# Interleaving the gate merge of a supertile with the next supertile's attention, in an eight-core hybrid decoder layer

### Which function is being tuned?

```python
h = x * (1 + ada[1]) + ada[0]
qn, qr, ckv, kr, u, bg, ga, gc = mixer_in(h, ...)          # one input projection
o = prompt_attention(qn, qr, ckv, kr, w_ukv)               # causal; or sample_attention over pages
cy = short_conv(full, conv_w, S)
# mixer_out:
y_a = o.reshape(B, T, N_HEADS * V_HEAD) @ w_oa
y_c = (b_g * conv_y) @ w_oc
m = sigmoid(g_a) * y_a + sigmoid(g_c) * y_c                # the "merge"; the gates are h @ w_g
mix = m @ w_o                                              # the out-projection
# finish:
x = layer_norm(ALPHA * x + g1 * mix, ln1_g, ln1_b)         # the normalisation
h2 = x * (1 + sc2) + sh2
f = (silu(h2 @ w_ff1) * (h2 @ w_ff3)) @ w_ff2
return layer_norm(ALPHA * x + g2 * f, ln2_g, ln2_b)
```

### Which lines change?

The supertiles of each prompt are taken from the longest (place 4) to the shortest. The merge is cut into 24 parts per supertile (eight pieces of gate, gate, products), and the parts of one supertile are spread over the attention steps of the next, on TensorE, ScalarE and VectorE alike; `oT` is read in SBUF, the merged rows go to memory as `mT_d`. The merge of the last supertile follows the attention. Out-projection and normalisation then go row tile by row tile (33 of them), the sample tile's merge between the first eight, and transposes of `h2` four rows behind. Buffers and weight loads are laid out anew: five groups of feed-forward weights are loaded after the attention, five more from row 8 on, and the last group and `w_f2` after all of `h2T` is stored.

```diff
+LAG = 4
-    heads = [(p, hh) for p in range(1, NS + 1) for hh in range(NH)]
+    order = [b * NST + q for b in range(PB) for q in range(NST, 0, -1)]
+    place = {p: i for i, p in enumerate(order)}
+    heads = [(p, hh) for p in order for hh in range(NH)]
...
+    def parts_at(k):
+        i = place[heads[blks[k][0]][0]]
+        if i == 0:
+            return []
+        a, k0, k1 = MERGES[i - 1], step0[i] + 4, step0[i + 1]
+        if k < k0:
+            return []
+        return [(a, i // 3, i % 3) for i in range(24 * (k - k0) // (k1 - k0), 24 * (k + 1 - k0) // (k1 - k0))]
+
+    def parts_after_row(n):
+        return [(NS, n, i) for i in range(3)] if n < 8 else []
...
 TensorE, attention step k
                     if i == maxrow_at(j) and j + 1 < len(heads):
                         maxrow(j + 1)
+                    for part in parts_at(k):
+                        merge(*part)
...
+            if part < 2:
+                o = open1("g", a, mc, part)
+                filled(mm(o[:, 0:n], lambda kc: w_g[:, kc, part * D + mc * 128:part * D + (mc + 1) * 128], lambda kc: hT2[:, kc, 0:n], 8))
+                return
+            if mc == 0:
+                if a == NS:
+                    h.wait_ge(oT_ld, 16)
+                else:
+                    h.wait_ge(*freed("oT", a + 1))
+            o = open2("yy", a, mc)
+            mm(o[:, 0:n], lambda kc: w_oa[:, kc, cc], lambda kc: oT[:, kc, 0:n], 4)
+            filled(mm(o[:, 512:512 + n], lambda kc: w_oc[:, kc, cc], lambda kc: cb2[:, kc, 0:n], 4))
...
 TensorE, behind the attention
-        sample_out()
-        for a in range(NS + 1):
-            merge(a)
-            out_proj(a)
+        for mc in range(8):
+            for part in range(3):
+                merge(LAST, mc, part)
+            if mc == 0:
+                sample_out()
+        for n in range(NROW):
+            out_row(n)
+            for part in parts_after_row(n):
+                merge(*part)
+            if n >= LAG:
+                h2_transposes(n - LAG)
...
 ScalarE, one TG buffer
+            h.wait_ge(*full("g", a, mc, part))
+            if m_no(a, mc) > 1:
+                h.wait_ge(m_rdy, m_no(a, mc) - 1)
+            after()
+            out(h.activation(out=TG[:, part, 0:n], in_=bank("g", a, mc, part)[:, 0:n], func=AF.Tanh, scale=0.5), "g", a, mc, part)
...
+        for n in range(NROW):
+            for part in parts_after_row(n):
+                merge(*part)
+            deviation(n)
+            if n >= 1:
+                normalise(n - 1)
+            if n >= LAG:
+                h2_out(n - LAG)
...
 VectorE
+            out(h.scalar_tensor_tensor(out=TG[:, :, 0:n], in0=TG[:, :, 0:n], scalar=1.0, in1=dbl("yy", a, mc).rearrange("p (g k) -> p g k", k=512)[:, :, 0:n],
+                                       op0=ALU.add, op1=ALU.mult), "yy", a, mc)
+            if c >= 2:
+                h.wait_ge(mT_st[c % 2], 16 * (c // 2))
+            after(1)
+            up(add(mTc[c % 2][:, 0:n], TG[:, 0, 0:n], TG[:, 1, 0:n]), m_rdy)
...
+        for n in range(NROW):
+            a, t = rows_of(n)
+            h.wait_ge(*full("wo", n))
...
+            out(h.scalar_tensor_tensor(out=tmp[:], in0=dbl("wo", n), scalar=0.5, in1=g1bc[:], op0=ALU.mult, op1=ALU.mult), "wo", n)
+            after(1)
+            up(h.scalar_tensor_tensor(out=R[t][:], in0=R[t][:], scalar=ALPHA, in1=tmp[:], op0=ALU.mult, op1=ALU.add))
+            stats(R[t], bst, mv[:, t, :], mv_rdy)
+            for part in parts_after_row(n):
+                merge(*part)
+            row_scale(n)
...
 GpSimd
+            step(h.tensor_tensor(out=ptmp[:], in0=R[t][:], in1=G2[:], op=ALU.mult))
+            if n >= 2:
+                h.wait_ge(*full("h2T", n - 2))
+            step(h.tensor_tensor(out=h2[n % 2][:], in0=ptmp[:], in1=B2[:], op=ALU.add), h2_rdy)
+            if n == 8:
+                h.wait_ge(*full("yy", NS, 7))
+                for g in range(NEARLY, NMID):
+                    ff_load(g)
...
+        for g in range(NMID, NFG):
+            ff_load(g)
         for k in range(11):
             h.dma_start(out=w_f2[:, 2 * k:2 * k + 2, :], in_=wd["w_ff2"].rearrange("(k p) n -> p k n", p=128)[:, 2 * k:2 * k + 2, :]).then_inc(f2_ld, 16)
```

More of the change, by code:

```diff
@@ L346, in group_a, with m_no, rows_of @@
         return a // NST if a < NS else PB
-    H2_LATE = {1 + 2 * t: (NS - 1, t) for t in range(TS)}
-    H2_LATE[9] = (NS, 0)
+    NROW = NS * TS + 1
+    MERGES = [p - 1 for p in order] + [NS]
+    LAST = MERGES[NS - 1]
+    H2_LATE = {1 + 2 * i: NROW - LAG + i for i in range(LAG)}
+    step0 = [blk_no[i * NH, 0] for i in range(NS)] + [len(blks)]
+    def m_no(a, mc):
+        return 8 * MERGES.index(a) + mc + 1
+    def parts_at(k):
[8 more added lines that the diff above has]
+        return [(NS, n, i) for i in range(3)] if n < 8 else []
+    def rows_of(n):
+        return n // TS, n % TS
     SMALL = ("krT", "qb", "mr", "xr", "pt", "pv", "ol", "h2T")
@@ L483, in rowmax @@
             last = 512 * d + w == W
-            m = h.matmul(o[:, 0:w], qT[p % 2][0:QKH, hh, t * 128:(t + 1) * 128], Kt[0:QKH, hh, 512 * d:512 * d + w], start=True, stop=not last)
+            m = h.matmul(o[:, 0:w], qT[place[p] % 2][0:QKH, hh, t * 128:(t + 1) * 128], Kt[0:QKH, hh, 512 * d:512 * d + w], start=True, stop=not last)
             if last:
@@ L507, in scores @@
                 w = SW - q0
-                m = h.matmul(o[:, off:off + w], Kt[0:QKH + 2, hh, kt * 128:(kt + 1) * 128], qT[p % 2][0:QKH + 2, hh, q0:SW], start=True, stop=not diag)
+                m = h.matmul(o[:, off:off + w], Kt[0:QKH + 2, hh, kt * 128:(kt + 1) * 128], qT[place[p] % 2][0:QKH + 2, hh, q0:SW], start=True, stop=not diag)
                 if diag:
@@ L541, in attention @@
             for j in range(2):
-                for t, d in chunks_of(0):
+                for t, d in chunks_of((order[0] - 1) % NST):
                     rowmax(j, t, d)
@@ L559, in attention @@
                     yield
-            out_transposes(NS)
+            out_transposes(order[-1])
         def sample_queries():
@@ L663, in merge @@
             n = 128 * tiles_a(a)
[L664 to L682, removed]
+            cc = slice(mc * 128, (mc + 1) * 128)
+            if mc == 0 and part == 0:
+                h.wait_ge(hc_ld, 32 * (MERGES.index(a) + 1))
+                if a == MERGES[0]:
+                    h.wait_ge(wg_ld, 16 * 16)
+            if part < 2:
+                o = open1("g", a, mc, part)
+                filled(mm(o[:, 0:n], lambda kc: w_g[:, kc, part * D + mc * 128:part * D + (mc + 1) * 128], lambda kc: hT2[:, kc, 0:n], 8))
+                return
@@ L683, in h2_transposes, with out_row @@
             for j in range(8):
-                m = h.transpose(o[:, j * 128:(j + 1) * 128], h2[t % 2][:, j * 128:(j + 1) * 128], ident[:])
+                m = h.transpose(o[:, j * 128:(j + 1) * 128], h2[n % 2][:, j * 128:(j + 1) * 128], ident[:])
             filled(m)
-        def out_proj(a):
-            if a == 0:
+        def out_row(n):
+            a, t = rows_of(n)
+            if n == 0:
                 h.wait_ge(wo_ld, 16 * 8)
[L690 to L697, removed]
+            if t == 0:
+                h.wait_ge(mT_ld[a % 2], 16 * (a // 2 + 1))
+            o = open2("wo", n)
+            for c in range(2):
+                m = mm(o[:, c * 512:(c + 1) * 512], lambda kc: mT[a % 2][:, kc, t * 128:(t + 1) * 128], lambda kc: w_o[:, kc, c * 512:(c + 1) * 512], 8)
+            filled(m)
@@ L927, in attention, with merge @@
                     maxrow(j + 1)
+                for part in parts_at(k):
+                    merge(*part)
                 yield
+        def merge(a, mc, part):
+            if part == 2:
+                return
+            n = 128 * tiles_a(a)
+            h.wait_ge(*full("g", a, mc, part))
[3 more added lines that the diff above has]
+            out(h.activation(out=TG[:, part, 0:n], in_=bank("g", a, mc, part)[:, 0:n], func=AF.Tanh, scale=0.5), "g", a, mc, part)
         def sample_weights(i):
@@ L987, in h2_out @@
             after()
[L988 to L994, removed]
-        for a in range(NS + 1):
-            for mc in range(8):
-                if mc == 0 and a:
-                    deviation(a - 1)
-                n = 128 * tiles_a(a)
-                h.wait_ge(*full("gg", a, mc))
-                if mc >= 2:
-                    h.wait_ge(*freed("yy", a, mc - 2))
-                elif a:
-                    h.wait_ge(*freed("yy", a - 1, 6 + mc))
-                after()
-                out(h.activation(out=TG[mc % 2][:, :, 0:n], in_=dbl("gg", a, mc).rearrange("p (g k) -> p g k", k=512)[:, :, 0:n], func=AF.Tanh, scale=0.5), "gg", a, mc)
-                if a and 1 <= mc <= TS:
-                    normalise(a - 1, mc - 1)
-                if 0 < a < NS and mc >= 5:
-                    h2_out(a - 1, mc - 5)
-            if 0 < a < NS:
-                h2_out(a - 1, 3)
```

(173 more changed lines are left out.)

252 lines of the change are left out of this document (108 added, 144 removed).

### Where does the old version spend its time?

One profiled execution on the slowest core, in us unless ns is written; L12 is line 12 of the kernel. 1 busy time (PEld: TensorE's weight loads), 2 busy tenths in 40 slices (PEclk: granted clock), 3 DMA queues, 4 the chain that ended last, 5 costly groups with the idle time before them and its releaser, 6 DMA issues.

```text
span 3706.2 us, 73654 instructions; the slowest of 8 cores (3677.5 to 3706.2 us)
## 1 busy us (share of the span) xinstructions
PE 3015.4 (81%) x24952; PEld 1766.0 (48%) x24952; DVE 2015.0 (54%) x3447; ACT 1284.6 (35%) x1898; POOL 492.7 (13%) x434
## 2 busy tenths in 40 slices
PE   0477888777867887887888689999778999999997
PEld 0245555455545555565655534444433444444444
DVE  0235666555657777767777545656522444434444
ACT  0134444444424555555555413232321122111121
POOL 2011111111111111111111113242340000000000
PEclk9789999898989999989999899999989999999998
DMA  9658976676888554664535473333393111101111
GB/s 159 143 116 151 154 147 144 118 143 122 148 163 146 100 102 99 120 129 82 104 73 92 92 150 129 111 130 121 111 172 62 57 57 46 55 26 52 57 49 41
DMA packets 186313, 395.80 MB, mean 107 GB/s; under 512 B 57954, under 2 KB 101090, under 8 KB 181346
## 3 DMA queue, kind: packets, MB, share of 16 engines
q0 software_dynamic: 71520, 194.93, 32.7%
q1 hardware_dynamic: 114436, 196.17, 17.8%
HBM read 497.31 MB, written 88.63 MB: 158 GB/s over the span
## 4 chain that ended last, share of the span: by engine, by line
PE 62%; DMA 11%; issue 10%; DVE 9%; ACT 5%; POOL 1%; another core or an unknown queue 1%; DVEq 0%; SPq 0%; ACTq 0%; POOLq 0%
PE ps_pair L388 31%; PE ps_pair L722 9%; PE ps_pair L584 6%; DMA sb_Xb<-pool,sb_ptT 5%; PE ps_pair L618 3%; PE ps_pair L484 2%; PE ps_pair L508 2%; PE ps_one L643 2%; DVE sb_smx L1290 2%; ACT sb_PTb L925 2%; DMA sb_w_f<-w_ff 1%; PE ps_one L632 1%; PE ps_pair L622 1%; PE ps_one L524 1%; DMA sb_wada<-w_ada 1%
## 5 line engine op out<-in xcount | busy, mean ns | idle before, releaser
L388 PE MATMUL ps_pair<-sb_h2Tb,sb_w_f 128*128 128x512 bf16 (+1 forms) x3168 | 638.1, 365 | 14.5 <-DVE sb_aT L1064 10.0
L388 PEld LDWEIGHTS ps_pair<-sb_h2Tb,sb_w_f 128*128 128x128 bf16 x3168 | 299.7, 99 | 349.7 <-issue 20.9
L1558 POOL DMA_INDIRECT sb_Xb<-pool,sb_ptT x256 | 243.4, 951 | 1620.4 <-PE ps_one L643 410.2
L584 PE MATMUL ps_pair<-sb_ident,sb_Xb 128*128 128x128 bf16 x4096 | 307.6, 241 | 137.2 <-DMA sb_Xb<-pool,sb_ptT 71.7
L1035 ACT ACTIVATE sb_SIL<-ps_pair 128x512 f32<-128x512 f32 (+1 forms) x198 | 111.1, 562 | 789.1 <-PE ps_pair L388 783.4
L1227 DVE TENSOR_REDUCE sb_mx<-ps_pair 128x1 f32<-128x512 f32 (+2 forms) x576 | 329.7, 617 | 63.9 <-PE ps_pair L484 38.2
L584 PEld LDWEIGHTS ps_pair<-sb_ident,sb_Xb 128*128 128x128 bf16 x4096 | 282.1, 110 | 159.3 <-issue 154.3
L939 ACT ACTIVATE sb_Ps<-ps_pair,sb_sm_n 128x1024 bf16<-128x1024 f32 (+1 forms) x136 | 145.6, 1070 | 564.9 <-DVE sb_sm_n L1292 377.3
L722 PE MATMUL ps_pair<-sb_w_f,sb_aT 128*128 128x512 bf16 x1452 | 317.2, 381 | 17.1 <-DMA sb_w_f<-w_ff 17.1
L925 ACT ACTIVATE sb_PTb<-ps_pair 128x1024 bf16<-128x1024 f32 x320 | 284.4, 898 | 116.6 <-PE ps_pair L508 59.3
L1064 DVE TENSOR_TENSOR sb_aT<-sb_SIL,ps_pair 128x512 bf16<-128x512 f32 (+1 forms) x198 | 126.9, 644 | 342.9 <-ACT sb_SIL L1035 339.6
(11 more groups left out here) (207 smaller groups left out, 4221.4 us busy)
## 6 DMA issues: line engine op xcount, KB each, us to landing
sb_w_f<-w_ff POOLq DMA_DIRECT2D x33, 512.0 KB, 37.9
x_d<-sb_R SPq DMA_DIRECT2D x33, 512.0 KB, 2.6
sb_RB<-x_d SPq DMA_DIRECT2D x33, 512.0 KB, 3.5
sb_xr<-xpT SPq DMA_DIRECT2D x64, 256.0 KB, 6.5
sb_R<-xp SPq DMA_DIRECT2D x32, 512.0 KB, 4.5
yp<-sb_RB SPq DMA_DIRECT2D x32, 512.0 KB, 2.7
sb_wada<-w_ada POOLq DMA_DIRECT2D x24, 512.0 KB, 29.1
h2T_d<-sb_h2T SPq DMA_DIRECT2D x33, 256.0 KB, 3.2
```

The costliest lines, as they stand in the source:

```text
L388: m = h.matmul(o, lhs(kc), rhs(kc), start=kc == 0, stop=kc == KC - 1)
L584: m = h.transpose(o[:, j * 128:(j + 1) * 128], X[:, j * KVL + kc * 128:j * KVL + (kc + 1) * 128], ident[:])
L1558: h.indirect_dma_start(out=Xb[m % NXB][:, :], out_offset=None, in_=pool_d[g][:, :], in_offset=bass.IndirectOffsetOnAxis(ap=ptT[0:NPG, 2 * ...
```

### What were the times without the change?

| | |
|---|---|
| time, median of 3 | 3713.31 us |
| profiled execution: its time, span of the slowest core | 3707.72 us, 3706.2 us |
| TensorE busy | 3015.4 us (81%) |
| VectorE busy | 2015.0 us (54%) |
| ScalarE busy | 1284.6 us (35%) |
| GpSimd busy | 492.7 us (13%) |
| chain that ended last, by engine | PE 62%, DMA 11%, issue 10%, DVE 9%, ACT 5% |
| mean granted TensorE clock, eight cores | 0.934 to 0.938 |

### Did it help?

The edit cost 0.91% of the run time.

The changed kernel takes 3748.32 us (median of 9 runs) against 3713.55 us of the kernel before (10 runs): a ratio of 1.0091, with a 95% interval of 1.0077 to 1.0106. It is slower by 0.9%, where 3600 us had been forecast. In some executions of either kernel one die of the chip shows a lower granted clock and a time up to 8% longer (here 4046.85 and 3932.92 us); the ratio and its interval are of the others.

What follows compares the result with a forecast made beforehand. TensorE was taken to set the pace, though not full, in the attention. Attention 1260, one merge about 50, rows 188 and 7 us made 1505 against about 1590 us; with 30 us fewer waits, about 115 us less: 3600 us, range 3550 to 3680.

Steps and rivals of the forecast that it cites:

- the attention would take 1260 us: Attention with seven prompt merges moved in: 815 us TensorE busy, plus 315 us moved work, plus 130 us waits.
- 315 us of TensorE work to move: Seven merges moved into the attention, at about 45 us of TensorE work each: gates about 30 us, products the rest.
- the waits to fall from 203 to 130 us: TensorE in the attention: first supertile keeps its fifth of the waits, half the rest goes, a little new waiting comes.
- I take 5.7 us a row, 188 us, and 7 us for the sample merge and hand-overs.: 33 rows after the attention: VectorE about 5 us a row with the root's wait, GpSimd two operations of 2.46 us.
- the sum: From 1100 us to the feed-forward part: attention, one merge, 33 rows, sample merge and hand-overs, 1505 us against about 1590 before.
- the merge ahead of them: The one prompt merge left between attention and rows was to take about 50 us.
- more weights are loaded sooner: Around the feed-forward part's start: the reason given for some 30 us of waits to go.
- The other small step: Waits of 22.5 and 17.1 us around the feed-forward part's start were to lose some 30 us.
- The strongest contrary way: Shared-ring stalls add 0.3 us per 168 moved parts (attention 1383 us), rows 6.5 us (215 us): 3750 us; slower overall, 0.09.

### Why was the prediction wrong?

**What was right.** It was said that TensorE waits in the attention for 203 of 1018 us, and that seven merges would fill part of that, so that the attention would take 1260 us, 242 us more than before. From the first score product to the last product with V it took 246 us more (1269 instead of 1023 us, mean of the eight cores). That the number came so close is partly luck, as two sizes in it were off and cancelled: I took 315 us of TensorE work to move, from a sum of groups whose times overlap, and some 262 us did (815 to 1077 us busy); I took the waits to fall from 203 to 130 us, and they fell only to 175 us. With the seven merges left out the attention took 241 us less on the slowest core, and the same as in the kernel before, so the new order costs nothing and each merge costs 34 us in its new place. In its old place it added 45 to 49 us between the rows of two supertiles. Had nothing else changed, the move would have gained about 90 us (an estimate: seven times the difference of 47 us, the mean there, and 34 us).

**The step that failed.** "I take 5.7 us a row, 188 us, and 7 us for the sample merge and hand-overs." The 33 rows took 291.7 us from the first to the last out-projection matmul, and another 24.5 us passed before the feed-forward part began: 316 us in place of 195 us. That is the main cause of the outcome: the end of the attention moved 252.6 us later, and the stretch from there to the feed-forward part shrank by only 195.9 us, where the sum had wanted some 325 us. From 1100 us to the feed-forward part it came to 1644.5 us instead of 1505 us; 121 of the 139.5 us lie in the rows, 13 us in the merge ahead of them (62.9 us instead of 50 us) and 5 us in the attention. The 5.7 us had the addition into the row buffer `R` too small (below), and the sum had no term for what the weights' loads, the first row and the change of prompt do to the rows.

**Why a row costs 7 to 14 us.** The merges had been the cover of the rows. A row's load, root, normalisation and GpSimd's two operations ran during the next supertile's merge, and a row itself cost 4.36 us. The change took the cover away, and this came out:

- VectorE and GpSimd. In the quiet stretch behind the change of prompt VectorE hardly waits for a load and a row takes 7.0 us. One row of it, 6.96 us, is 4.36 us as before, 1.2 us for the root's wait and two small operations that now come once a row, and 1.5 us because the addition into `R` takes 2.74 us while GpSimd works. I had priced the addition at 1.3 us, its mean in a stage where GpSimd seldom ran beside it; without this the row would be 5.6 us, near the 5.7 us of the sum. Over 32 distances between rows 7.0 us make 223 us. This split is read from the trace. The one run that touched it, with GpSimd's multiplication left out, shortened the additions by 9.7 us in sum and the row part by 7 us; it left most of the collisions in place, so it neither proves the share nor refutes it.
- The weights' loads. I wrote that "more weights are loaded sooner" and counted it as 30 us gained. Five groups of weights on the GpSimd queue took the row loads from 5.3 to 13.7 us each and cost the row part 31 us, shown by loading them at the last row; that made the feed-forward part 33 us longer, so the time of the whole hardly moved (3739.79 us in one run). The Trainium skill states, in "DMA: Bandwidth & Descriptors", section "Issuing engines are not separate DMA queues", that DMAs from different engines run on the same 16 DMA engines. This trace agrees: SyncE's row loads took 13.7 us beside the GpSimd queue's weights and 5.3 us without them.
- The first row (22.6 us, with loads for the sample tile's merge in it) and the change of prompt (20.8 us, of which some 7 us are a load and 7 us three GpSimd operations that the next row load waits behind). They cost 16 and 14 us above 7.0 us; both had lain under a merge.

The order on SyncE's queue is no limit of its own. A row load does stand behind a store that waits for ScalarE (the load at 2608.67 us behind the store at 2607.99 us, behind the copy that ended at 2607.92 us), and VectorE waited 43 us for row loads in all. But 38.4 of these 43 us lie at the change of prompt and on or just behind the weights' loads. With the loads issued ahead of the stores the wait for them fell to 33 us, the wait for the row of gates grew from 11.7 to 22.9 us, and the row part lost only 7 us of 292 us. So I was also wrong, after the result, to expect 215 to 240 us from the loads alone.

**The other small step.** Of the two pauses around the start of the feed-forward part (22.5 and 17.1 us) 30 us were to go. They became 22.3 and 23.3 us: the load of its first input now stands behind the last rows' stores, and the last weights wait for the last row as before.

The strongest contrary way that I named (stalls of the shared ring in the attention, rows at 6.5 us, 3750 us) gave nearly the right time, but for a half wrong reason, and so by luck: the attention had no such stall, and the rows were slower still.

**What stays open.** What the rows would take without the collisions, with the weights out of their way, was not run. From the durations above, 33 rows at 5.6 us would be some 185 us and 33 rows at 7.0 us some 230 us; both are estimates.

### What carries over to other kernels?

Before work is moved out of a stage to fill holes elsewhere, ask what it covered: every chain that ran beneath it (loads, small reductions, a slow engine's share) is bare afterwards, and its price per step is the whole cycle through its buffers and queues, not the busiest engine's sum. Price an operation from rows where the same neighbours run beside it, and check what the DMA engines must do per step in the shortened stage, in time and not only in bytes: here 59 MB fell into 317 us, where 68 MB had had 549 us before, and a fifth of the bytes could take 39% of the engines' time. When an edit moves a wait, look for where it went before calling the limit found: it can come back on the next load. And look at the mean beside the median when an edit takes away only part of a collision.

### What did the runs show of the hardware?

VectorE and GpSimd hold each other up, in this trace as if one waited for the other's whole operation. In the timeline of the kernel with row loads first, GpSimd's multiplication runs from 2650.26 to 2652.61 us; VectorE's addition into `R`, begun at 2650.95 us, ends at 2653.69 us, 1.08 us behind it, and alone it takes 1.23 us. GpSimd's addition, begun at 2652.81 us, then takes 3.09 us instead of 2.34 us. VectorE's operation with one input in PSUM kept 1.22 to 1.23 us in all 33 rows of the changed kernel. The Trainium skill states, in "SBUF — State Buffer", section "Who interferes with whom", that a VectorE instruction with two SBUF inputs contends with a GpSimd instruction that reads SBUF, and that one with at most one SBUF input, outside the two-port modes, does not. The trace agrees: 2.74 us against 1.23 us for the first kind, 1.22 to 1.23 us throughout for the second.

TensorE's granted clock was 0.97 on the mean in the attention with the merges, where it was busy for 86% of the time, and 0.70 to 0.89 in the row stretches, where it was busy for 32% to 71% (1 stands for 2.4 GHz and 0.5 for 1.2 GHz, so these are means over both levels): a matmul of the out-projection took 436 ns on the mean instead of 394 ns. VectorE waited 11.4 us in all for these matmuls to open a row, so this cost the rows little.
